# Feed-forward weights loaded as f32 and converted on the way into SBUF by GpSimd's DMA queue, instead of from a bf16 copy in DRAM

## The edit

The up and down units are no longer cast to `wbf`. In every tile GpSimd issues a DMA for each of these 19 units that reads f32 from `wplain` (the same weights laid out without the gap) and writes bf16 into the ring buffer of `wA`. The issues stand at fixed places of GpSimd's program: one before the output residual, one inside it behind its fifth add, one behind the pooling edges, eleven in the steps of `ffn`, five at its end. Each waits for the ring buffer to come free. The Sync queue skips these units, and TensorE waits for them on semaphores of their own. The casts to `wbf` are the 15 of the other weights only, and 19 of them and 4 times 19 loads from `wbf` go away for 4 times 19 converting loads.

```diff
-CAST_ORDER = ["in0", "in1"] + FIRST_UNITS + UP_UNITS + DOWN_UNITS
+DIRECT_TILES = (0, 1, 2, 3)
+CAST_ORDER = ["in0", "in1"] + FIRST_UNITS
...
 def weight_uses(nmain):
     uses = ["in0", "in1"]
+    direct = []
     for j in range(nmain):
         uses += TILE_UNITS if j else FIRST_UNITS
         if j + 1 < nmain:
             uses += ["in0", "in1"]
+        if j in DIRECT_TILES:
+            direct += range(len(uses), len(uses) + len(UP_UNITS + DOWN_UNITS))
         uses += UP_UNITS + DOWN_UNITS
-    return uses
+    return uses, direct
...
+    wplain = din("wplain", [NU - UIDX["up0"], 128, UCAP])
...
+            if i in direct:
+                pe.wait_ge(s_wD[r % 3], direct_at[i][1])
+            else:
+                earlier = sum(1 for k in direct if ring == "A" and k < i and direct_at[k][0] % 3 == r % 3)
+                pe.wait_ge((s_wB if ring == "B" else s_wA)[r % 3], 16 * (r // 3 + 1 - earlier))
...
-                if i in (0, 2):
+                if i == 0:
                     cast_weights(1)
...
                 po_.tensor_tensor(out=x[:, ot, 0:n], in0=x[:, ot, 0:n], in1=tf[:, u % 3, 0:n], op=ALU.add).then_inc(s_x2, 1)
+                if which == "out" and t["j"] in DIRECT_TILES and ot == 4:
+                    load_direct()
...
         def back(t):
             j, n = t["j"], t["n"]
             if j:
                 add_resid(mains[j - 1], "dn")
-            if j == 0:
-                for ot in (1, 3, 5, 7):
-                    full_wait(po_, ("b", j, 2, ot))
-                    cast_weights(1)
             for ot in range(8):
...
-                if j == 0 and ot in (1, 5):
-                    cast_weights(1)
...
+            if j in DIRECT_TILES:
+                load_direct()
             add_resid(t, "out")
             if j + 1 < NM:
                 pool_edges(mains[j + 1])
+            if j in DIRECT_TILES:
+                load_direct()
 
         def ffn(t):
             j = t["j"]
-            for q in range(10):
-                if j == 0:
-                    full_wait(po_, ("gt", 0, 2 * q))
-                    cast_weights(1)
+            for q in range(11):
+                if j in DIRECT_TILES:
+                    load_direct()
                 if j + 1 < NM:
                     if q == 1:
                         pool_sums(mains[j + 1])
...
+            if j in DIRECT_TILES:
+                for ot in range(5):
+                    load_direct()
...
+        def load_direct():
+            i = direct[n_direct[0]]
+            n_direct[0] += 1
+            r = direct_at[i][0]
+            ui = UIDX[wuses[i]]
+            tot = unit_cols(wuses[i])
+            full_wait(po_, unit_done[ring_uses[r - 3]])
+            po_.dma_start(out=wA[r % 3][:, 0:tot], in_=wplain[ui - UIDX["up0"], :, 0:tot]).then_inc(s_wD[r % 3], 16)
...
+                if i in direct:
+                    rings[ring].append(i)
+                    nxt["w"] += 1
+                    nxt[ring] += 1
+                    continue
                 sp.wait_ge(s_cv[ui], 16)
```

More of the change, by code:

```diff
@@ L340, in build @@
     hflag = cst[:, 288:289]
-    wuses = weight_uses(NM)
+    wuses, direct = weight_uses(NM)
+    ring_uses = [i for i, nm in enumerate(wuses) if nm not in SMALL]
+    direct_at = {}
+    for i in direct:
+        r = ring_uses.index(i)
+        direct_at[i] = (r, 16 * (1 + sum(1 for k in direct_at if direct_at[k][0] % 3 == r % 3)))
     unit_done = {}
@@ L347, in build @@
     s_wA = [sem(f"wldA{i}") for i in range(3)]
+    s_wD = [sem(f"wdirect{i}") for i in range(3)]
     s_wB = [sem(f"wldB{i}") for i in range(3)]
@@ L533, in weights @@
             seen[ring] += 1
-            pe.wait_ge((s_wB if ring == "B" else s_wA)[r % 3], 16 * (r // 3 + 1))
+            if i in direct:
[3 more added lines that the diff above has]
+                pe.wait_ge((s_wB if ring == "B" else s_wA)[r % 3], 16 * (r // 3 + 1 - earlier))
             return (wB if ring == "B" else wA)[r % 3], i
@@ L2309, in cast_weights @@
                               in_=wsrc[ui, :, :, 0:tot // NPC]).then_inc(s_cv[ui], 16)
+        def load_direct():
[6 more added lines that the diff above has]
+            po_.dma_start(out=wA[r % 3][:, 0:tot], in_=wplain[ui - UIDX["up0"], :, 0:tot]).then_inc(s_wD[r % 3], 16)
+        n_direct = [0]
         n_cast = [0]
@@ L2486, in prep_inputs @@
     wsrc = np.stack([unit_host(u, W) for u in UNITS])
+    wplain = np.zeros((NU - UIDX["up0"], 128, UCAP), f32)
+    for i in range(UIDX["up0"], NU):
+        tot = unit_cols(UNITS[i][0])
+        wplain[i - UIDX["up0"], :, 0:tot] = wsrc[i, :, :, 0:tot // NPC].reshape(128, tot)
     wp = g("w_pool")
@@ L2551, in prep_inputs @@
             "ch": np.stack([sconv[s].T.reshape(NFF, 128, HC).transpose(1, 0, 2) for s in ss], axis=2),
-            "wsrc": wsrc, "wpool": wpool, "prm": prm, "s5p": s5p, "cst": cst.astype(f32),
+            "wsrc": wsrc, "wplain": wplain, "wpool": wpool, "prm": prm, "s5p": s5p, "cst": cst.astype(f32),
         }
```

## What the kernel has to compute

```python
def conv_ffn(h, buf, w_ffn_up, w_dw, b_dw, w_ffn_down):
    L = h.shape[1]
    up = h @ w_ffn_up                      # 1024 x 5632
    a, g = jnp.split(up, 2, axis=-1)
    ext = jnp.concatenate([buf.astype(a.dtype), a], axis=1)
    conv = ext[:, 0:L] * w_dw[0]
    for k in range(1, CONV_W):
        conv = conv + ext[:, k:k + L] * w_dw[k]
    conv = conv + b_dw
    act = jax.nn.gelu(conv) * g
    return act @ w_ffn_down, ext[:, -(CONV_W - 1):]    # 2816 x 1024

def layer(x, mk, mv, ssm_re, ssm_im, pool_buf, conv_buf, pos0, p):
    h = rmsnorm(x, p['g_pre1'])
    z = h @ p['w_in']
    ...
    merged = (gates[:, :, 0] * (y_ssm @ p['w_br_ssm'])
              + gates[:, :, 1] * (y_pool @ p['w_br_pool'])
              + gates[:, :, 2] * (y_mem @ p['w_br_mem']))
    x = x + rmsnorm(merged @ p['w_out'], p['g_post1'])
    h2 = rmsnorm(x, p['g_pre2'])
    f, conv_new = conv_ffn(h2, conv_buf, p['w_ffn_up'], p['w_dw'], p['b_dw'], p['w_ffn_down'])
    x = x + rmsnorm(f, p['g_post2'])
```

## The kernel as it stood

| what | value |
|---|---|
| time, median of 3 | 1425.25 us (1423.87 to 1429.66) |
| profiled execution: its time, its span | 1425.84 us, 1424.3 us |
| TensorE matmuls busy | 1220.7 us, 86% |
| VectorE / ScalarE / GpSimd busy | 57% / 39% / 26% |
| DMA queue of hardware (Sync): MB, share of 16 engines | 143.68, 31.0% |
| DMA queue of software (GpSimd): MB, share of 16 engines | 44.57, 24.2% |
| HBM read, written | 223.56 MB, 39.65 MB |

### Profiler output for the unedited kernel

How to read it: one execution, slowest core, us unless ns; L and a number is a source line. 1 busy time by engine, 2 the same in 40 slices (tenths; PEclk the granted TensorE clock), 3 DMA queues, 4 the chain that set the end, 5 groups by cost and what they waited for, 6 DMA issues and landing times.

```text
span 1424.3 us, 29271 instructions; the slowest of 8 cores (1411.4 to 1424.3 us)
## 1 busy us (share of the span) xinstructions
PE 1220.7 (86%) x10368; PEld 957.0 (67%) x10368; DVE 808.7 (57%) x1612; ACT 559.5 (39%) x1201; POOL 367.8 (26%) x472
## 2 busy tenths in 40 slices
PE   1989968858898888999988999999879999959992
PEld 0566645646686766878767777787667777838882
DVE  6776686385235766533557787234676852157713
ACT  3644434332354334424532343344434533343331
POOL 0669650373223100024310002243000022330003
PEclk9999978888898999989979999999899999969997
DMA  9795976669999999552314325532232353304331
GB/s 185 133 131 94 130 116 162 113 109 174 156 180 158 191 183 167 189 195 105 119 60 141 109 103 184 195 104 90 92 117 103 105 181 136 134 30 149 130 123 65
DMA packets 39774, 190.12 MB, mean 133 GB/s; under 512 B 9040, under 2 KB 9936, under 8 KB 25936
## 3 DMA queue, kind: packets, MB, share of 16 engines
q1 hardware_dynamic: 25984, 143.68, 31.0%
q0 software_dynamic: 13648, 44.57, 24.2%
HBM read 223.56 MB, written 39.65 MB: 185 GB/s over the span
## 4 chain that ended last, share of the span: by engine, by line
PE 51%; DVE 22%; issue 10%; ACT 7%; DMA 4%; POOL 4%; DVEq 1%; ACTq 0%; POOLq 0%; SPq 0%
PE ps L554 34%; DVE s_arena L2051 5%; DVE s_arena L2054 4%; DVE s_arena L2048 3%; DMA s_wA<-wbf 2%; PE ps L599 2%; ACT s_arena L1381 2%; PE ps L885 2%; DVE s_arena L1901 2%; PE ps L621 2%; DMA s_arena<-wsrc 2%; PE ps L568 2%; DVE s_arena L2027 2%; PE ps L883 1%; PE ps L784 1%
## 5 line engine op out<-in xcount | busy, mean ns | idle before, releaser
L554 PE MATMUL ps<-s_arena,s_wA 128*128 128x260 bf16 (+1 forms) x6656 | 811.0, 280 | 60.7 <-DVE s_arena L2027 30.7
L554 PEld LDWEIGHTS ps<-s_arena,s_wA 128*128 128x128 bf16 x6656 | 651.0, 99 | 193.2 <-issue 83.5
L2250 POOL TENSOR_TENSOR s_arena<-s_arena 128x520 f32<-128x520 f32 (+1 forms) x64 | 97.7, 1550 | 499.5 <-DVE s_arena L1938 499.5
L1947 DVE SCALAR_TENSOR_TENSOR s_arena<-s_arena,ps 128x520 f32<-128x520 f32 (+1 forms) x96 | 66.8, 697 | 179.9 <-PE ps L554 78.4
L1938 DVE SCALAR_TENSOR_TENSOR s_arena<-s_arena,s_prm,s_rstd 128x520 f32<-128x520 f32 (+1 forms) x64 | 84.6, 1362 | 130.1 <-ACT s_rstd L1129 130.1
L1381 ACT ACTIVATE s_arena<-s_arena 128x520 bf16<-128x520 f32 (+1 forms) x88 | 55.7, 632 | 240.3 <-DVE s_arena L2054 240.3
L1279 ACT ACTIVATE s_arena<-ps,s_hbias 128x520 f32<-128x520 f32 (+1 forms) x96 | 66.6, 697 | 157.7 <-PE ps L554 157.7
L2027 DVE TENSOR_TENSOR s_arena<-ps,s_arena 128x520 bf16<-128x520 f32 (+1 forms) x88 | 61.7, 702 | 80.6 <-ACT s_arena L1381 58.8
L1106 ACT ACTIVATE s_sq<-s_arena 128x520 bf16<-128x520 f32 (+1 forms) x120 | 75.4, 636 | 20.9 <-POOL s_arena L2250 12.7
L2051 DVE SCALAR_TENSOR_TENSOR s_arena<-s_arena,s_prm 128x520 f32<-128x520 f32 (+1 forms) x88 | 72.1, 819 | 9.6 <-DVE s_arena L2048 0.5
L599 PE MATMUL ps<-s_arena,s_wA 128*128 128x512 bf16 x192 | 48.3, 400 | 29.5 <-ACT s_arena L1444 28.9
(11 more groups left out here) (244 smaller groups left out, 1603.8 us busy)
## 6 DMA issues: line engine op xcount, KB each, us to landing
s_wA<-wbf SPq DMA_DIRECT2D x84, 1024.0 KB, 5.6
s_wA<-wbf SPq DMA_DIRECT2D x32, 704.0 KB, 4.1
wbf<-wsrc POOLq DMA_DIRECT2D x21, 1024.0 KB, 26.4
s_wA<-xpre POOLq DMA_DIRECT2D x12, 1024.0 KB, 12.1
s_wB<-wbf SPq DMA_DIRECT2D x20, 512.0 KB, 7.1
s_arena<-xT SPq DMA_DIRECT2D x3, 2080.0 KB, 10.8
yT<-s_arena SPq DMA_DIRECT2D x3, 2080.0 KB, 7.5
wbf<-wsrc POOLq DMA_DIRECT2D x8, 704.0 KB, 38.5
```

The source lines that it names most:

```text
L554: ins = pe.matmul(ap[:, hf, 0:hn], lh, rh[:, hf * hn:(hf + 1) * hn], start=kc == 0, stop=kc == kcn - 1)
L2250: po_.tensor_tensor(out=x[:, ot, 0:n], in0=x[:, ot, 0:n], in1=tf[:, u % 3, 0:n], op=ALU.add).then_inc(s_x2, 1)
```

## Expected

TensorE and VectorE were taken to pace the feed-forward, in tile 0 too. Sum: -6.9 + 2.5 + 1.5 = -2.9 us, so 1422.3 us; predicted 1422 us, 1409 to 1442 in 8 of 10 cases.

## Measured

New time over old: 0.9953, so close to no change.

The kernel took 1419.69 us (median of 6 runs, 1417.7 to 1421.03), against 1426.1 us for the kernel before (6 runs): a ratio of 0.9953, 95% interval 0.9940 to 0.9966. That is 6.4 us, where 2.9 were forecast. In the experiments some executions ran in a second, slower state, with the cores of one or both dies at a lower granted clock; every median, mean and ratio here is of the other executions.

The account below looks back on a forecast made before the run.

Parts of the forecast that it names:

- The removed weight waits, 6.9 us, are nearly all that the change can give.: Feed-forward of tile 0: TensorE waits 6.9 us for weights in four waits, nearly everything the removed casts can give back.
- The new loads just keep up, 8.1 us a unit; 1.5 us for waits.: Up units of tile 1: converting queue takes about 8.1 us a unit against 8.2 us asked; waits add 1.5 us.
- The issue within the residual adds costs 4 x 0.63 = 2.5 us.: GpSimd's issue behind the fifth of eight residual adds, which feed the next norm, adds 4 x 0.63 = 2.5 us.
- On the other side, eight cores reading f32 together make a unit take 9 us.: 44 up units take 9 us instead of 8.1, pacing TensorE by 0.8 us each: 1456 us; chance of slower 0.26.

## Afterwards

### Why the prediction missed the main cause and was half right in size

The main cause of the gain is a side effect of the waits that came with the new loads. The converting loads stand in GpSimd's program, each behind a wait for a free ring buffer, and these waits hold back the first pooling sum in the feed-forward of tiles 1 and 2. Before, this add (128 x 1140, 2.26 us) ran at the head of the feed-forward and stretched one VectorE step from 0.76 to 2.39 us; TensorE stood 2.31 us, and its clock fell to 1.2 GHz there, near 740 us, on seven of eight cores, and again some 150 us later, near 895 us in the next tile's gates, on six. After the change it fell at neither place on any core. The time was won at the later falls and not at the wait: matmuls 5100 to 5900, around the stretched step, took 97.8 us before and 97.6 us after on average over the cores, while the gates of tile 2, where TensorE sets the pace, took 23.6 and 21.3 us and those of tile 3 took 22.6 and 21.3 us, of 3.8 us won between tile 1 and tile 3 in all.

With these waits alone added to the kernel before, and no converting load, the ratio was 0.9960 (0.9931 to 0.9989), the size of the change's 0.9953, though part of it came at other places, and in tile 3 the clock still fell on seven cores. With all converting loads and the two sums put back to their old times it was 0.9997 (0.9972 to 1.0022).

- **"The removed weight waits, 6.9 us, are nearly all that the change can give."** This step failed, twice. The waits did go, but the feed-forward of tile 0 became only 1.0 us shorter on average over the cores (113.4 to 112.4 us): VectorE paces it, and TensorE's waits for VectorE rose from 9.2 to 12.6 us on the core whose row was read. Nor is that 1.0 us tied to the casts: the same piece took 114.8 us in a second profile of the kernel before, and 112.2 us with nothing added but the waits in tiles 1 to 3, all casts and some weight waits kept. With the 19 feed-forward casts simply left out there was no weight wait at all and the time did not move (1.0001, 0.9975 to 1.0028). And 6.9 us was the worst core; the others had 1.4 to 4.9 us. A wait may be counted as gain only where no other engine is about to end the same stretch: the prediction had named VectorE as pacing the feed-forward and still booked the wait in full.
- **"The new loads just keep up, 8.1 us a unit; 1.5 us for waits."** Their effect was right, the size not: the queue needed 6.7 us a unit over the run, an up unit landed in 9.7 us where 12.1 was taken from the prefix loads, and TensorE waited for a converting load once, 0.3 us, on one core of eight. The average of 8.1 us had casts from DRAM to DRAM in it, which also write to DRAM.
- **"The issue within the residual adds costs 4 x 0.63 = 2.5 us."** It cost 0.57 us of GpSimd in tile 1, of which 0.4 us was left in the length of the adds, and nothing on TensorE's path: from matmul 4978, still in the input projection, to 5150, in the feed-forward, the cores took 26.2 us before and 26.1 us after.
- **"On the other side, eight cores reading f32 together make a unit take 9 us."** It did not come about: HBM reads rose from 223.56 to 258.16 MB and the rate over the span from 185 to 198 GB/s.
- **What was left out.** The prediction said that most issues fall where GpSimd is idle, which is true, and did not ask what the waits in front of them do to the work behind. That order was in the diff: the first sum had stood behind nothing in tiles 1 and 2, and now stands behind the end of the second up unit. Held back, it gave more than the casts did.

The direction was right and the time of 1422 us was 2.3 us off, but that was luck, from a sum whose largest term was nearly worthless: -6.9 should have been -1 at most, +2.5 and +1.5 about 0, and the missing term is some -3.8 us for the mean core and -6.8 us for the slowest in one profile of each kernel (-2.8 and -5.1 against the second profile of the kernel before).

Two things stay open. No run shows how a short wait at the head of one tile's feed-forward is tied to the lower clock 150 us later, where TensorE was busy for all 20 us of the window at a granted clock of 0.83; it is shown only that moving the sums moves both. In five profiles with the first sum early (the kernel before twice, once without the feed-forward casts, and the kernel after with both sums or the first put back), TensorE's wait of 2.31 us is there on all 40 cores, and the clock fell at the later place on 29 of them; in the three with the sum held back (the kernel after, the converting loads in tiles 1 to 3 alone, the waits alone) the wait is on none of 24 and that fall on two. But the later fall does not follow from the earlier one core by core: six of the 29 had kept the upper clock at 740 us, and seven of the 30 cores whose clock fell at 740 us kept it later. The falls in tile 3 are weaker still: three cores before, two in the second profile of the same kernel, seven with the waits alone. The Trainium skill, "TensorE: Matmul & The Clock Gate", section "What's actually happening", says that the clock is set by how busy the engine has been recently. The fall at 740 us, behind the wait, agrees with it, though one core of eight had the same wait of 2.31 us and no fall; the one at 895 us is not explained by it in this trace. And whether the first sum alone brings the whole loss back was not settled: with only that sum put back, the time, 0.9974 (0.9943 to 1.0006) of before, allows both, while the mean of the cores (1418.1 against 1418.5 us) and the lower clock were nearly those of before.

### What to carry to other kernels

When waits or DMA issues are put into an engine's program, list what stands behind them and when it used to run: an idle engine's work can be moved by a wait that costs the engine nothing. Do not count a wait of TensorE as gain until the second-slowest engine of that stretch has been checked; if it is nearly as late, the wait only changes its name. Where the time is that of the slowest of eight cores, compare all cores between the same two instructions: the mean here moved by 3.8 us and the slowest by 6.8. A second profile of the unchanged kernel shows how much of that is chance; here it took off 1.0 and 1.7 us.

### What was not expected of the hardware

A GpSimd add of 2.26 us stretched a VectorE step that ran beside it from 0.76 to 2.39 us, and, in the kernel after, an add of 2.10 us stretched a step of 0.55 us to 1.88 us.

TensorE's clock fell to 1.2 GHz for 3.4 us at the same matmuls of the program on most cores in both profiled executions of the kernel before (near 740 us on seven cores of eight in each, near 895 us on six and five). In the gates of tile 2, matmuls 6400 to 6600 took 24.6 us with two such stretches and 21.3 us with none, 1.7 us for each.

The converting load of 1 MB from f32 landed in 9.7 us, against 6.5 us for the bf16 copy by the Sync queue in the same kernel:

```profile
s_wA<-wbf SPq DMA_DIRECT2D x40, 1024.0 KB, 6.5
```
